# Thirteen weight chunks of a decoder's expert pass multiplied in float32 as they land

## The chip, the cores and the metric

One Trainium2 chip; the kernel runs as one program on eight of its cores, without exchange between them. Each core has TensorE (PE), VectorE (DVE), ScalarE (ACT), GpSimd (POOL) and the sync engine (SP), which issues nearly all transfers. The metric is the device time of the slowest core in microseconds. The time before is 2153.77 us, the median of 3 runs (2152.83 to 2157.1).

## The reference

A hybrid decoder trunk of 2 layers on 512 tokens of width 1024. Layer 0: short convolution, expert layer, gated embedding. Layer 1: dilated window attention on a shared K/V, expert layer, gated embedding. The expert layer (PEER) is what matters here:

```python
q = (hf @ w_q).reshape(n_tok, PEER_HEADS, 2, PEER_HALF)
sub = jnp.einsum('thpc,hpkc->thpk', q, sub_keys)
top_s, top_i = lax.top_k(sub, PEER_TOPK)              # 16 of 128 keys, twice for each of 8 heads
...                                                   # 16 best of the 256 sums: expert_idx, gates
act = jnp.einsum('cd,ced->ce', xb, u[idx])
a = g * jax.nn.gelu(act, approximate=False)
y = jnp.einsum('ce,ced->cd', a, v[idx])               # 128 of 16384 experts for each token
```

All of it is in float32, and the results are compared with that.

## The kernel before, in words

Each core computes 128 own tokens of the output. In layer 0 it also carries the tokens that its attention will look at (320 columns, three tiles); in layer 1 only its own 128 (`OWN`, one tile, `span.by_rows` is true). Nothing is gathered: a core multiplies its tokens with all 16384 experts of `peer_u`, applies gelu, multiplies with a gate that is zero for experts that a token didn't pick, and multiplies the result with all of `peer_v`. Each table is 64 MB and is streamed from HBM in 64 chunks of 128x2048 float32 (1 MB).

**Chunks in halves.** The kernel multiplies float32 data in parts: ACT makes `hi`, the chunk cast to a reduced type (F32R) (`split_hi`, L217 to 226), DVE makes `lo` = raw - `hi` (`split_lo`, L228 to 237), and PE sums three products, hi x hi, hi x lo and lo x hi (`three`, L253 to 257). Raw chunks land in five slots (`raw`, `RAW` = 5). SP loads chunk k + 5 (`load_chunk`, L200) once the `lo` of chunk k is made, as the raw slot is free then; its queue runs in order. `hi` and `lo` have three slots each in the changed pass: `split_hi(k)` waits until PE has ended chunk k - 3, and so does `split_lo(k)`. Chunk 0 of a pass is split by the pass before (`led`), and the pass over peer_u splits chunk 0 of peer_v as its chunk 64 and loads the first five raw chunks of peer_v (`self.load_chunk(sp, k + RAW, ...)` at the end of the loop at L835).

**The changed pass** is `expert_acts` (L740) of the second layer, `by_rows`: the tokens' halves `h_hi` and `h_lo` (128x128 blocks) are the stationary operand and 512 columns of the chunk the moving one. A chunk is four blocks of 512 columns, 12 matmuls (L1086 to 1098); two chunks make one bank of 4x128 experts by 128 tokens. Four engines run their lists in an order written out by hand:

- PE: for each k `products(k)`; after even chunks 2n a `turn_rows(n - 2)`, four transposes of a finished row of gelus (L1077 to 1084); from chunk 41 on also `quads(j)`, which build the gates of 8 tokens from one-hot rows (L1106 to 1120, plain float32 matmuls of 128 columns).
- ACT: for k from 0 to 39: on odd k `gelu_rows(k)` (waits for the end of chunk k, writes a slot of `act_rows`, L883 to 892); on even k `turned_out_rows(k)` (waits for the turn behind chunk k, L894 to 903); then `split(k + 3)`. From k = 40 on `one_hot` and `gates_out` stand between as well, and the split is that of k + 4.
- DVE: for k from 0 to 39 `low(k + 2)` (the `lo`), then the part of the router that has its place at k: `H` = 40 chunks for 8 parts, so one at k = 0, 5, 10, ..., 35 (top 16 of the halves, twice; the sums; `locate`, whose result POOL looks up, L697). From k = 40 on `low(k + 3)`, the one-hot rows `hot_rows`, and the products of gates and gelus (`gates_met`, `acts_met`).
- `act_rows` has `ROWS` = 3 slots: gelu n waits for the turn of n - 3.

A barrier ends the pass; then `expert_sum` (L1153) streams peer_v with the same helpers and `SP` goes on from chunk 5 of it. The other passes (queries, attention, convolution, layer 0) use the same helpers with other shapes.

Of the kernel before, what the change touches and what calls it, by code (L numbers as in the profile page):

```python
# [113 lines left out]
class Kernel:  # L114
    def __init__(self, nc, ctx, a):
# [14 lines left out]
        self.lo_of = []  # L130
        for name in ("turned_done", "turned_out", "rows_done", "rows_out", "ring_stored0", "ring_stored1", "ring_stored2",
                     "quad_done", "quad_out", "hot1_ready_act", "hot2_ready", "gates_stored0",
                     "gates_stored1", "ys_done", "at_scores", "at_masked", "at_w_turned", "at_w_out", "at_values",
                     "at_out", "at_weights"):
            self.counter(name, CREDITS)
# [28 lines left out]
    def begin(self, total, more, ctx, tag, slots=(2, 2), pool=()):  # L164

        self.slots, self.total, self.more = slots, total, bool(more)
        if slots[0] > 2:
            self.hi_more = self.tensor(f"w_hi_{tag}", [P, slots[0] - 2, CHUNK], F32R, ctx)  # L170
        if slots[1] > 2:
            self.lo_more = self.tensor(f"w_lo_{tag}", [P, slots[1] - 2, CHUNK], F32R, ctx)
        for k in range(len(self.lo_of) - self.chunks, total + self.more):
            e = int(k in pool)
            self.lo_counts[e] += 1
            self.lo_of.append((self.lo_ready[e], self.lo_counts[e]))

    def end(self):

        self.first_slots = tuple(self.slot(part, self.total) for part in range(2))  # L180
        assert max(self.first_slots) < 2
        self.led = int(self.more)
        self.chunks += self.total

    def slot(self, part, k):


        slots, first = self.slots[part], self.first_slots[part]
        step = -1 if slots == 3 and first == 1 else 1
        return (first + step * k) % slots  # L190

    def hi(self, k):
        n = self.slot(0, k)
        return self.split_hi_kept[:, n, :] if n < 2 else self.hi_more[:, n - 2, :]

    def lo(self, k):
        n = self.slot(1, k)
        return self.split_lo_kept[:, n, :] if n < 2 else self.lo_more[:, n - 2, :]
# [17 lines left out]

    def split_hi(self, act, used, k):  # L217
        if k < self.led:
# [4 lines left out]
        if k >= self.slots[0]:  # L223
            products, per = used
            act.wait_ge(products.sem, products.base + (k + 1 - self.slots[0]) * per)
        act.activation(self.hi(k), self.raw[:, c % RAW, :], ACT.Copy).then_inc(self.hi_ready, 1)  # L226

    def split_lo(self, eng, k, used=None):  # L228
        if k < self.led:
            return  # L230
        c = self.chunks + k
        if used and k >= self.slots[1]:

            products, per = used
            eng.wait_ge(products.sem, products.base + (k + 1 - self.slots[1]) * per)
        eng.wait_ge(self.hi_ready, c + 1)
        eng.tensor_tensor(self.lo(k), self.raw[:, c % RAW, :], self.hi(k).bitcast(F32), ALU.subtract).then_inc(self.lo_of[c][0], 1)  # L237

    def chunk_split(self, pe, k):

        pe.wait_ge(*self.lo_of[self.chunks + k])
# [498 lines left out]
    def expert_acts(self, layer, span, h_hi, h_lo, u_src, sub, v_src, ring, weighed):  # L740
# [26 lines left out]
        LAG, ROWS = 2, 3  # L767
# [25 lines left out]
        with ExitStack() as ctx:  # L793
            t = lambda n, s, dt=F32: self.tensor(f"{n}{layer}", s, dt, ctx)
            self.begin(total, True, ctx, f"pu{layer}", slots)
# [36 lines left out]
            with self.nc.Block() as block:  # L832
# [142 lines left out]
                def _(dve):  # L975
# [17 lines left out]
                    for k in range(ahead):  # L993
                        low(k)
                    for k in range(H):
# [79 lines left out]
                def _(pe):  # L1075
# [10 lines left out]
                    def products(k, after=lambda b: None):  # L1086
# [4 lines left out]
                        hi, lo = self.hi(k), self.lo(k)  # L1091
                        n = k // 2
                        if k % 2 == 0 and n >= 2:

                            pe.wait_ge(rows_ready.sem, rows_ready.base + n - 1)
                        for kk in range(DK // 2):
                            w, d = slice(kk * 512, (kk + 1) * 512), k % 2 * (DK // 2) + kk
                            last = self.three(pe, bank[n % 2][:], h_hi[:, d, :], h_lo[:, d, :], hi[:, w], lo[:, w],
                                              d == 0, d == DK - 1)
# [43 lines left out]
            for s, n in ((done, per_chunk * total), (out, fours_copied(fours) if span.by_rows else outs * stores),  # L1143
                         *((ring_sem[r], 0 if span.by_rows else 16 * len(range(r, stores, RING))) for r in range(RING)),
                         (four_met, fours_met(fours) if span.by_rows else 0), (quad_met, nq if span.by_rows else 0), (rows_ready, turned_fours), (four_turned, turned_fours),
                         (routed, 1), (exped, 1), (gated, 1), (turned_n, 3), (turned_out, 3),
# [849 lines left out]
```

## Time and profile before

| | |
|---|---|
| median of 3 runs | 2153.77 us (2152.83 to 2157.1) |
| profiled execution | 2136.75 us |
| its span, slowest core (7) | 2135.0 us; all cores 2124.0 to 2135.0 |
| busy in the span | PE 1904.4 (89%), DVE 1377.2 (65%), ACT 1040.8 (49%), POOL 58.3 (3%) |
| DMA | 429.20 MB, mean 201 GB/s |
| mean granted clock | 0.953 to 0.959 |

Times in the trace are microseconds from the start of the span; the profiled execution is one execution, told with its own time, and the span is what its slowest core took from first to last instruction. PE is the matmul side of TensorE, PEld its weight loads, which run beside it. L237 is line 237 of the kernel; a helper's line stands for all passes that call it, so tile names (`acc_pu`, `w_hi_pu`) and stretches of time are used to tell them apart. "w_hi_pu" is the third slot of `hi` in this pass. A matmul's duration includes its way through the array, so the distance between starts, not the duration, is what it costs in a row.

### The profile page before, as it was taken

The numbers are of one execution on the slowest core, as the hardware profiler recorded it, in microseconds if no ns is written. First come the engines' busy times: TensorE is split into PE (matmuls) and PEld (weight loads), VectorE is DVE, ScalarE is ACT, GpSimd is POOL, SyncE is SP. The second block draws the span as 40 slices with busy tenths as digits, with TensorE's granted clock in tenths as the row PEclk, the third lists the DMA queues.
The fourth block names the chain that finished last, engine by engine and source line by source line (L and its number), as shares of the span: only waits on it lengthen the run. The fifth ranks groups of instructions, "written<-read, shape, count | busy, mean of one in ns | idle before, by whom it ended". The sixth has DMA issues, their size and how long they took to land. (4 is left out here: it accounts for less than half of the span.)

```text
span 2135.0 us, 27916 instructions; the slowest of 8 cores (2124.0 to 2135.0 us)
## 1 busy us (share of the span) xinstructions
PE 1904.4 (89%) x11108; PEld 1739.3 (81%) x11108; DVE 1377.2 (65%) x2326; ACT 1040.8 (49%) x1249; POOL 58.3 (3%) x51
## 2 busy tenths in 40 slices
PE   5977999999999995999999997796767888989996
PEld 4976999999999995999999996575545667777774
DVE  2263379898766653555455534546857889998885
ACT  4333353434777652333333323424546657767774
POOL 0000000001000000000000000000200101000000
PEclk9998999999999997999999998898899989999998
DMA  6223346565566678777777723134166776669994
GB/s 198 99 98 103 136 144 217 195 202 172 190 224 215 235 248 254 233 243 236 238 241 239 261 99 106 70 119 150 67 208 228 276 245 235 226 217 344 340 345 144
DMA packets 108016, 429.20 MB, mean 201 GB/s; under 512 B 8816, under 2 KB 64112, under 8 KB 65392
## 3 DMA queue, kind: packets, MB, share of 16 engines
q1 hardware_dynamic: 89040, 385.48, 53.2%
q10 hardware_dynamic: 18848, 41.95, 5.5%
q8 instruction: 88, 1.44, 0.3%
q14 instruction: 40, 0.33, 0.1%
HBM read 384.94 MB, written 42.47 MB: 200 GB/s over the span
## 5 line engine op out<-in xcount | busy, mean ns | idle before, releaser
L237 DVE TENSOR_TENSOR w_lo<-raw,w_hi 128x2048 fp32r<-128x2048 f32 x236 | 574.6, 2437 | 423.2 <-ACT w_hi L226 386.2
L226 ACT ACTIVATE w_hi<-raw 128x2048 fp32r<-128x2048 f32 x236 | 452.0, 1915 | 354.1 <-PE y L257 195.7
L257 PE MATMUL acc_pu<-h_hi_p,w_lo 128*128 128x320 f32 x1024 | 316.3, 309 | 0.0
L255 PE MATMUL y<-a_hi,w_hi 128*128 128x320 f32 x688 | 215.1, 313 | 26.9 <-DVE a_lo L1270 19.0
L255 PE MATMUL acc_pu<-h_hi_p,w_hi 128*128 128x320 f32 x688 | 215.0, 313 | 1.6 <-PEq L591 1.6
L256 PE MATMUL y<-a_lo,w_hi 128*128 128x320 f32 x688 | 214.7, 312 | 0.0
L257 PE MATMUL y<-a_hi,w_lo 128*128 128x320 f32 x688 | 214.5, 312 | 0.0
L256 PE MATMUL acc_pu<-h_lo_p,w_hi 128*128 128x320 f32 x688 | 212.8, 309 | 0.0
L257 PEld LDWEIGHTS acc_pu<-h_hi_p,w_lo 128*128 128x128 f32 x1024 | 192.3, 188 | 0.0
L879 ACT ACTIVATE acts_ring<-acc_pu 128x320 f32<-128x320 f32 x128 | 56.2, 439 | 225.0 <-PE acc_pu L257 212.2
L255 PEld LDWEIGHTS y<-a_hi,w_hi 128*128 128x128 f32 x688 | 131.1, 191 | 27.4 <-issue 19.2
L237 DVE TENSOR_TENSOR w_lo_v<-raw,w_hi_v 128x2048 fp32r<-128x2048 f32 x42 | 96.3, 2292 | 76.4 <-ACT w_hi_v L226 76.0
L226 ACT ACTIVATE w_hi_v<-raw 128x2048 fp32r<-128x2048 f32 x42 | 80.5, 1917 | 107.3 <-PE y L257 92.1
L256 PEld LDWEIGHTS y<-a_lo,w_hi 128*128 128x128 f32 x688 | 131.1, 191 | 0.0
L257 PEld LDWEIGHTS y<-a_hi,w_lo 128*128 128x128 f32 x688 | 131.0, 190 | 0.0
L255 PEld LDWEIGHTS acc_pu<-h_hi_p,w_hi 128*128 128x128 f32 x688 | 129.3, 188 | 2.0 <-issue 1.7
L256 PEld LDWEIGHTS acc_pu<-h_lo_p,w_hi 128*128 128x128 f32 x688 | 129.3, 188 | 0.0
L1024 DVE TENSOR_SCALAR hot<-iota,picks_turned 128x128 f32<-128x128 f32 x448 | 120.3, 352 | 0.0
L1119 PE MATMUL quad<-hot 128*128 128x128 f32 x896 | 110.7, 276 | 7.9 <-issue 7.1
L1119 PEld LDWEIGHTS quad<-hot 128*128 128x128 f32 x896 | 106.9, 191 | 12.5 <-issue 10.2
L255 PE MATMUL acc_pu<-h_hi_p,w_hi_pu 128*128 128x320 f32 x336 | 105.1, 313 | 0.0
L257 PE MATMUL y<-a_hi,w_lo_v 128*128 128x320 f32 x336 | 103.9, 309 | 0.0
(352 smaller groups left out, 4045.1 us busy)
## 6 DMA issues: line engine op xcount, KB each, us to landing
raw<-in_peer_u SPq DMA_DIRECT2D x128, 1024.0 KB, 6.4
raw<-in_peer_v SPq DMA_DIRECT2D x128, 1024.0 KB, 10.8
expert_acts<-acts_ring ACTq DMA_DIRECT2D x64, 320.0 KB, 3.8
expert_gates<-sub ACTq DMA_DIRECT2D x10, 2048.0 KB, 9.1
a_raw<-expert_acts SPq DMA_DIRECT2D x15, 1280.0 KB, 8.5
a_gate<-expert_gates SPq DMA_DIRECT2D x15, 1280.0 KB, 15.7
raw<-in_peer_wq SPq DMA_DIRECT2D x16, 1024.0 KB, 7.3
raw<-in_a_w_in SPq DMA_DIRECT2D x12, 1024.0 KB, 6.2
```

The costliest lines, as they stand in the source:

```text
L226: act.activation(self.hi(k), self.raw[:, c % RAW, :], ACT.Copy).then_inc(self.hi_ready, 1)
L237: eng.tensor_tensor(self.lo(k), self.raw[:, c % RAW, :], self.hi(k).bitcast(F32), ALU.subtract).then_inc(self.lo_of[c][0], 1)
L255: pe.matmul(out, lhi, rhi, start=first, stop=False)
L256: pe.matmul(out, lhi, rlo, start=False, stop=False)
L257: return pe.matmul(out, llo, rhi, start=False, stop=last)
L879: act.activation(ring[:, k % RING, b * W:(b + 1) * W], bank[n % 4][:, 0:W], ACT.Gelu).then_inc(out.sem, 1)
L1024: placed = dve.tensor_scalar(oh2[:, q % OHS, r, :], self.iota[:], turned[:, 1, t2:t2 + 1], turned[:, 2, t2:t2 + 1], ALU.is_equal, ALU.mult)
L1119: last = pe.matmul(token, oh1[:, q % OHS, r, :], oh2[:, q % OHS, r, :], start=True, stop=True)
```

## The change

Of the 64 chunks of the second layer's pass over peer_u thirteen are `whole`: k = 3, 7, ..., 39 (ten) and 47, 55, 63. For these ACT casts nothing and DVE subtracts nothing; PE waits for the raw chunk and multiplies it as float32 with `h_whole` (h_hi + h_lo, made once by DVE behind its first two `low`), one matmul for each 512 columns and not three. A whole chunk's raw slot is free when PE has ended the chunk. The slots of `hi` and `lo` go round over the split chunks alone, three as before, so chunk k waits for the third split chunk ahead of it. `act_rows` has two slots and not three. The counts of `hi_ready` are kept in a list, as chunks are left out. Other passes have no whole chunks.

```diff
--- before.py
+++ after.py
@@ -128,6 +128,7 @@
         self.lo_of = []
+        self.hi_of = []
         for name in ("turned_done", "turned_out", "rows_done", "rows_out", "ring_stored0", "ring_stored1", "ring_stored2",
                      "quad_done", "quad_out", "hot1_ready_act", "hot2_ready", "gates_stored0",
                      "gates_stored1", "ys_done", "at_scores", "at_masked", "at_w_turned", "at_w_out", "at_values",
@@ -161,23 +162,29 @@
 
 
 
-    def begin(self, total, more, ctx, tag, slots=(2, 2), pool=()):
-
+    def begin(self, total, more, ctx, tag, slots=(2, 2), whole=(), used=None):
 
 
         self.slots, self.total, self.more = slots, total, bool(more)
+        self.whole = frozenset(whole)
+        self.split_ks = [k for k in range(total + self.more) if k not in self.whole]
         if slots[0] > 2:
             self.hi_more = self.tensor(f"w_hi_{tag}", [P, slots[0] - 2, CHUNK], F32R, ctx)
         if slots[1] > 2:
             self.lo_more = self.tensor(f"w_lo_{tag}", [P, slots[1] - 2, CHUNK], F32R, ctx)
         for k in range(len(self.lo_of) - self.chunks, total + self.more):
-            e = int(k in pool)
-            self.lo_counts[e] += 1
-            self.lo_of.append((self.lo_ready[e], self.lo_counts[e]))
+            if k in self.whole:
+                products, per = used
+                self.hi_of.append(None)
+                self.lo_of.append((products.sem, products.base + (k + 1) * per))
+                continue
+            self.lo_counts[0] += 1
+            self.hi_of.append(self.lo_counts[0])
+            self.lo_of.append((self.lo_ready[0], self.lo_counts[0]))
 
     def end(self):
 
-        self.first_slots = tuple(self.slot(part, self.total) for part in range(2))
+        self.first_slots = tuple(self.slot(part, len(self.split_ks) - self.more) for part in range(2))
         assert max(self.first_slots) < 2
         self.led = int(self.more)
         self.chunks += self.total
@@ -186,15 +193,19 @@
 
 
         slots, first = self.slots[part], self.first_slots[part]
-        step = -1 if slots == 3 and first == 1 else 1
-        return (first + step * k) % slots
+        if slots < 3:
+            return (first + k) % slots
+        places = [first, 1 - first, 2]
+        if (len(self.split_ks) - self.more) % 3 == 2:
+            places = [first, 2, 1 - first]
+        return places[k % 3]
 
     def hi(self, k):
-        n = self.slot(0, k)
+        n = self.slot(0, self.split_ks.index(k))
         return self.split_hi_kept[:, n, :] if n < 2 else self.hi_more[:, n - 2, :]
 
     def lo(self, k):
-        n = self.slot(1, k)
+        n = self.slot(1, self.split_ks.index(k))
         return self.split_lo_kept[:, n, :] if n < 2 else self.lo_more[:, n - 2, :]
 
     def load_chunk(self, sp, k, src):
@@ -214,31 +225,37 @@
             for k in range(min(RAW, src.shape[0])):
                 self.load_chunk(sp, done + k, src[k])
 
+    def slot_free(self, eng, part, k, used):
+
+        n = self.split_ks.index(k) - self.slots[part]
+        if used and n >= 0:
+            products, per = used
+            eng.wait_ge(products.sem, products.base + (self.split_ks[n] + 1) * per)
+
     def split_hi(self, act, used, k):
-        if k < self.led:
+        if k < self.led or k in self.whole:
             return
 
         c = self.chunks + k
         act.wait_ge(self.raw_landed[c % RAW], 16 * (c // RAW + 1))
-        if k >= self.slots[0]:
-            products, per = used
-            act.wait_ge(products.sem, products.base + (k + 1 - self.slots[0]) * per)
+        self.slot_free(act, 0, k, used)
         act.activation(self.hi(k), self.raw[:, c % RAW, :], ACT.Copy).then_inc(self.hi_ready, 1)
 
     def split_lo(self, eng, k, used=None):
-        if k < self.led:
+        if k < self.led or k in self.whole:
             return
         c = self.chunks + k
-        if used and k >= self.slots[1]:
-
-            products, per = used
-            eng.wait_ge(products.sem, products.base + (k + 1 - self.slots[1]) * per)
-        eng.wait_ge(self.hi_ready, c + 1)
+        self.slot_free(eng, 1, k, used)
+        eng.wait_ge(self.hi_ready, self.hi_of[c])
         eng.tensor_tensor(self.lo(k), self.raw[:, c % RAW, :], self.hi(k).bitcast(F32), ALU.subtract).then_inc(self.lo_of[c][0], 1)
 
     def chunk_split(self, pe, k):
 
-        pe.wait_ge(*self.lo_of[self.chunks + k])
+        c = self.chunks + k
+        if k in self.whole:
+            pe.wait_ge(self.raw_landed[c % RAW], 16 * (c // RAW + 1))
+        else:
+            pe.wait_ge(*self.lo_of[c])
 
     def ahead(self, total, lead, follow):
 
@@ -764,7 +781,7 @@
         pairs_at = lambda k: [j for j in range(pairs) if pair_place[j] == k]
 
         fours = total // 2
-        LAG, ROWS = 2, 3
+        LAG, ROWS = 2, 2
         done, out = c("turned_done"), c("turned_out")
         rows_ready, four_turned = c("acts_gelu"), c("acts_turned")
         per_chunk = 1 if span.by_rows else 2
@@ -792,7 +809,10 @@
         acts, gates = self.acts, self.gates
         with ExitStack() as ctx:
             t = lambda n, s, dt=F32: self.tensor(f"{n}{layer}", s, dt, ctx)
-            self.begin(total, True, ctx, f"pu{layer}", slots)
+            whole = [k for k in range(total) if k < H and k % 4 == 3 or k >= H and k % 8 == 7] if span.by_rows else []
+            self.begin(total, True, ctx, f"pu{layer}", slots, whole, (done, per_chunk))
+            h_whole = t("h_whole", [P, DK, P]) if span.by_rows else None
+            h_made = c("h_whole_made")
             best = t("best", [P, units, TOPK])
             picks = t("picks", [P, 2, units * TOPK])
             act_rows = t("act_rows", [P, ROWS, 4 * NKEY]) if span.by_rows else None
@@ -992,6 +1012,8 @@
 
                     for k in range(ahead):
                         low(k)
+                    if span.by_rows:
+                        dve.tensor_tensor(h_whole[:], h_hi[:].bitcast(F32), h_lo[:].bitcast(F32), ALU.add).then_inc(h_made.sem, 1)
                     for k in range(H):
                         low(k + ahead)
                         for n in parts_at(k):
@@ -1088,15 +1110,21 @@
                             self.turned_chunk(pe, bank, h_hi, h_lo, lambda n: W, done, out, k, after)
                             return
                         self.chunk_split(pe, k)
-                        hi, lo = self.hi(k), self.lo(k)
                         n = k // 2
                         if k % 2 == 0 and n >= 2:
 
                             pe.wait_ge(rows_ready.sem, rows_ready.base + n - 1)
+                        if k in self.whole:
+                            pe.wait_ge(h_made.sem, h_made.base + 1)
                         for kk in range(DK // 2):
                             w, d = slice(kk * 512, (kk + 1) * 512), k % 2 * (DK // 2) + kk
-                            last = self.three(pe, bank[n % 2][:], h_hi[:, d, :], h_lo[:, d, :], hi[:, w], lo[:, w],
-                                              d == 0, d == DK - 1)
+                            if k in self.whole:
+                                last = pe.matmul(bank[n % 2][:], h_whole[:, d, :], self.raw[:, (self.chunks + k) % RAW, w],
+                                                 start=d == 0, stop=d == DK - 1)
+                            else:
+                                hi, lo = self.hi(k), self.lo(k)
+                                last = self.three(pe, bank[n % 2][:], h_hi[:, d, :], h_lo[:, d, :], hi[:, w], lo[:, w],
+                                                  d == 0, d == DK - 1)
                         last.then_inc(done.sem, 1)
                         for b in range(2):
                             after(b)
@@ -1143,7 +1171,7 @@
             for s, n in ((done, per_chunk * total), (out, fours_copied(fours) if span.by_rows else outs * stores),
                          *((ring_sem[r], 0 if span.by_rows else 16 * len(range(r, stores, RING))) for r in range(RING)),
                          (four_met, fours_met(fours) if span.by_rows else 0), (quad_met, nq if span.by_rows else 0), (rows_ready, turned_fours), (four_turned, turned_fours),
-                         (routed, 1), (exped, 1), (gated, 1), (turned_n, 3), (turned_out, 3),
+                         (h_made, 1 if span.by_rows else 0), (routed, 1), (exped, 1), (gated, 1), (turned_n, 3), (turned_out, 3),
                          (located, groups), (absed, pairs), (hot1_act, pairs), (hot1_dve, pairs), (hot2, nq),
                          (quad, nq), (quad_out, nq),
                          *((g_stored[r], 0 if span.by_rows else 16 * len(range(r, W // GT, 2))) for r in range(2))):
```

## Rows read from the trace of the kernel before

**Rows 1.** Stretch: its us; busy us of PE, PEld, DVE, ACT, POOL; PEclk, DMA, GB/s.

```profile
1621.30:1760.00 138.70, 114.63 (x485) 90.61 (x485) 117.30 (x247) 85.57 (x69) 6.55 (x1) 0.93 0.75 259
1760.00:1898.30 138.30, 124.25 (x668) 102.57 (x667) 136.30 (x232) 103.25 (x174) 6.54 (x1) 0.98 0.64 227
1899.00:2090.00 191.00, 181.93 (x749) 138.39 (x750) 161.40 (x96) 137.08 (x95) 0.00 (x0) 0.99 0.97 330
```

**Rows 2.** Timeline of ACT, 1655 to 1675 us: start, length, instruction, [idle before, releaser].

```profile
1660.56 0.60 ACT L892 ACTIVATE act_rows<-acc_pu 128x512 f32<-128x512 f32 x1 [0.39 <-PE acc_pu L257]
...
1663.79 0.60 ACT L903 ACTIVATE weighed<-acc_pu 128x512 f32<-128x512 f32 x1 [0.83 <-PE acc_pu L1083]
1664.29 1.91 ACT L226 ACTIVATE w_hi<-raw 128x2048 fp32r<-128x2048 f32 x1
```

**Rows 3.** Groups of instructions, each form apart, 1621 to 1899 us: busy, mean | idle.

```profile
L226 ACT ACTIVATE w_hi<-raw 128x2048 fp32r<-128x2048 f32 x43 | 82.2, 1911 | 0.4 <-PEq L591 0.4
...
L237 DVE TENSOR_TENSOR w_lo_pu<-raw,w_hi_pu 128x2048 fp32r<-128x2048 f32 x21 | 48.2, 2298 | 7.6 <-ACT w_hi_pu L226 7.6
...
L1119 PE MATMUL quad<-hot 128*128 128x128 f32 x256 | 32.8, 279 | 7.1 <-issue 7.1
```

**Rows 4.** Timeline of DVE, 1643 to 1653 us.

```profile
1645.68 0.87 DVE L635 MAX8 vals<-sub 128x8 f32<-128x128 f32 x4
...
1650.37 2.27 DVE L237 TENSOR_TENSOR w_lo_pu<-raw,w_hi_pu 128x2048 fp32r<-128x2048 f32 x1
```

**Rows 5.** Timeline of PE, 1652 to 1673 us: the starts of chunks 8 and 13.

```profile
1652.69 0.50 PE L255 MATMUL acc_pu<-w_hi_pu,h_hi_p 128*128 128x512 f32 x1 [2.98 <-DVE w_lo_pu L237]
...
1672.29 0.50 PE L255 MATMUL acc_pu<-w_hi,h_hi_p 128*128 128x512 f32 x1 [2.55 <-DVE w_lo L237]
```

**Rows 6.** Waits of PE in the head: total, times, longest.

```profile
PE acc_pu L255 <- DVE w_lo L237: 18.5, 7, 5.3
...
PE acc_pu L255 <- DVE w_lo_pu L237: 5.5, 2, 3.0
```

**Rows 7.** Busy time of each engine as in rows 1, and granted clock, behind gap and without.

```profile
1672.00:1676.00 4.00, 3.71 (x16) 3.03 (x17) 4.00 (x3) 0.78 (x3) 0.00 (x0) 1.00 0.42 102
1733.00:1740.00 7.00, 6.68 (x20) 5.28 (x21) 4.67 (x3) 0.51 (x2) 0.00 (x0) 0.56 0.78 222
```

**Rows 8.** Timeline of PE, 1659 to 1664 us.

```profile
1659.66 0.40 PE L255 MATMUL acc_pu<-w_hi,h_hi_p 128*128 128x512 f32 x1
...
1662.93 0.39 PE L257 MATMUL acc_pu<-w_hi,h_lo_p 128*128 128x512 f32 x1
1663.16 0.60 PE L1083 MATMUL acc_pu<-ident,act_rows 128*128 128x128 f32 x4
1663.51 0.47 PE L255 MATMUL acc_pu<-w_hi_pu,h_hi_p 128*128 128x512 f32 x1
```

**Rows 9.** Timeline of PE: plain float32 matmuls of the attention and of the quads.

```profile
1534.74 1.67 PE L1783 MATMUL s<-kT,qT_all 128*128 128x256 f32 x6
...
1837.81 1.06 PE L1119 MATMUL quad<-hot 128*128 128x128 f32 x8
```

**Rows 10.** Instructions of line 1783 on PE: duration in ns, least, median, most.

```profile
L1783 PE MATMUL s<-kT,qT_all x48: 379/432/737, 1522.8 to 1544.2; 128*128 128x320 f32 x32, 128*128 128x256 f32 x16
```

**Rows 11.** DMA issues of 1621:1900 and of 1900:2090: KB each, median us to landing.

```profile
raw<-in_peer_u SPq DMA_DIRECT2D x59, 1024.0 KB, 6.4
...
raw<-in_peer_v SPq DMA_DIRECT2D x59, 1024.0 KB, 10.7
raw<-in_ple_wg SPq DMA_DIRECT2D x4, 1024.0 KB, 11.1
```

**Rows 12.** Timeline of queue SP, 1890 to 1903 us.

```profile
1891.21 0.33 SPq L206 DMA_DIRECT2D raw<-in_peer_v  x1
...
1900.93 0.33 SPq L206 DMA_DIRECT2D raw<-in_peer_v  x1
```

**Rows 13.** Waits in the tail, 1760 to 1899 us: total, times, longest.

```profile
ACT hot L917 <- PE quad L1119: 11.9, 13, 2.1
```

## The prediction

> **What bounds the kernel now.** I began with the busy time of each engine in stretches of the second layer's expert block [rows 1]. The changed pass runs from 1621.3 us (chunk 0 starts on PE) to 1898.3; I cut it at 1760.0, where chunk 35 starts. In the first half (the head, chunks 0 to 34) no engine is full: PE 114.6 of 138.7 us, DVE 117.3, DMA 0.75. In the second (the tail) DVE is busy for 136.3 of 138.3 us: it is the bound. In the pass over peer_v that follows DMA is at 0.97, and the change touches no part of it.
>
> The head is a ring with too little slack. ACT's order shows it [rows 2]: the gelu at 1660.56 and the copy at 1663.79 both wait for PE, and the cast comes behind them (1664.29). In front of every split(k + 3) stands an instruction that waits for PE to end chunk k, so a cast starts 0.5 us (k odd: gelu) or 1.0 us (k even: turn, then copy) after that end. With a cast of 1.91 us and a subtract of 2.3 [rows 3], chunk k + 3 is ready 4.8 or 5.3 us after done(k), while PE has two more chunks, 6 us, as cover. Eight times in the pass DVE puts a part of the router between. One such place [rows 4]: router from 1645.68 on, next subtract only at 1650.37; and PE stands idle for 2.98 us before chunk 8 at 1652.69 [rows 5]. These waits of PE add up to 18.5 + 5.5 = 24 us in nine gaps in the head, the longest 5.3 us [rows 6]. A gap costs more than itself: over 1733 to 1740 the granted clock is 0.56, nearly all at 1.2 and not 2.4 GHz; over 1672 to 1676 it is 1.00 [rows 7].
>
> **The price of a chunk on PE.** From the matmul at 1659.66 to the one at 1662.93 [rows 8] are 14 steps, 0.233 us each; the twelve of a chunk in halves make 2.80 us. A turn of four puts 0.35 us between (1663.16 to 1663.51) [rows 8], and the restart behind it takes it to some 0.44. A pair of chunks is 6.0 us. Full float32 at 128x512 is nowhere in the trace, but narrower ones are. The 256 records of L1119 [rows 3] stand for 32 quads x 4 = 128 matmuls: one float32 matmul leaves two. The six records of L1783 that begin at 1534.74 (one head: two of 256 columns, four of 320) take 1.67 us [rows 9], the last 0.43 [rows 10]: 1.24 us for 1472 columns, 0.84 ns a column, 0.431 us at 512, 0.862 for both. The eight at 128 columns take 1.06 [rows 9], the last 0.28 [rows 3]: 0.87 ns a column, 0.90 us. Four such matmuls make a whole chunk 3.45 to 3.6 us. I take 3.45, from the wider rows: +0.64 (at most +0.8) over 2.80.
>
> The Trainium skill, FP8 and Floating Point Precision, section TensorE Precision Notes, gives true FP32 four passes. As an estimate from it, a whole chunk would be 4 x 4 x 0.233 = 3.73 us, +0.93, and the head's gain 2.3 us smaller; the rows at 256 and 320 columns speak for less.
>
> **The head, chunks 0 to 34.** Before, 138.7 us. Bare work is 35 x 2.80 + 16 turns x 0.44 = 105.0; the other 33.7 are the 24 of waits and 9.7 of low clock and restarts. After the change chunks 3, 7, ..., 31 are whole: 8 x 0.64 = +5.1. What stays of the gaps, with part m between low(5m + 2) and the next low, and t = 0 at done(5m - 1):
> - m = 1 and 4: low(7) and low(23) are gone. For m = 4 the part ends at 9.3, the subtract of 24 at 11.5, and PE, with whole chunk 23 in its cover, wants it at 12.7; m = 1 starts a subtract earlier still. Both gaps (3.0 at chunk 8) go.
> - m = 2 and 6: the split chunk behind the part is still first; the whole one in the cover (11, 31) gives only its 0.64. 2.55 at chunk 13 [rows 5] becomes 1.9, the other 1.8.
> - m = 5: low(27) is gone, so the part comes a chunk earlier against PE: 5.3 becomes 1.6.
> - m = 3: some 1.5 stay at 18; the second gap, at 19, goes, as 19 is whole.
> - m = 0: the gap at chunk 3 goes, 0.5 may come at chunk 4.
> That is 7.3, say 8. The wait ahead of chunk 1 stays, 1.3. The h_whole add is new on DVE ahead of lo(2). The trace has no tensor_tensor of this shape; 128x2048 takes 2.3 us [rows 3], so 1.2 for 1024 columns, of which 0.4 shows (0 to 1.2), as lo(2) has 0.8 us in hand. Of the 9.7 of low clock, which follows the gaps, I keep 4 (2 to 8). Sum: 105.0 + 5.1 + 8 + 1.3 + 0.4 + 4 = 123.8, a gain of 14.9.
>
> **The tail.** DVE is full, so it goes by DVE's work. The subtracts of 39, 47, 55 and 63 go (35's lies ahead of the cut): 4 x 2.2 us, the pitch of two in a row, is 8.8. PE's own work is 29 chunks x 2.80 + 14 turns x 0.44 + 256 quad records x 0.11 = 116, with 5 x 0.64 = 119, below 138.3 - 8.8 = 129.5. So the +0.64 is hidden here by DVE, and 8.8 is the gain; 0 if a wait takes its place.
>
> **Costed at nothing.** ACT's 13 casts (24.8 us): ACT is at 85.6 and 103.3 [rows 1], so its freed time lies beside PE's and DVE's. Act rows: gelu n now waits for turn n - 2, not n - 3; PE issues that turn behind chunk 2n, and gelu n waits for chunk 2n + 1 anyway. Without that cover a turn of 0.44 us would show at each of the 32. PE's wait for h_made: met by 1627, asked for at chunk 3. Queue SP: a whole chunk frees its raw slot at done(k) and no longer when its subtract ends. In the head that was about done(k - 3) + 5, so it is 4 us later, and the loads of k + 6 and k + 7 stand behind it. Issued at T = done(k), the load of k + 5 lands at T + 6.4 [rows 11]; its cast can't start before done(k + 2), T + 6. The next two follow at 3.03 us (63 loads in 191 us of the peer_v pass [rows 1, 11]), for casts due at T + 9.2 and T + 12.7. And PE wants chunk k + 5 only at T + 12.7, which leaves 2 us more. The mean of 3.5 us a chunk is above 3.03.
> Chunk 63 is whole, so the last early load of peer_v goes out at 1898.3 and not at 1891.21 [rows 12]. SP's next load comes at 1900.93 only [rows 12], and DMA has room there: 0.5 us, 0 to 3.
>
> **Sum.** -14.9 - 8.8 + 0.5 = -23.2 us. It is made against the profiled execution, 2136.75 us (span 2135.0), so 2113.6. The median of the runs shown is 2153.77, 17 us above that execution; the same difference from it gives 2131 us.
>
> **The rivals.**
> 1. The tail gives nothing: with fewer subtracts the ring of cast, gelu, one-hot and quads bounds it. For it: ACT waits 11.9 us for quads there [rows 13]. Against it: DVE idles for only 2 us in all. -14.9 + 0.5 is 2139 us.
> 2. The head keeps its low clock and more of its gaps (13 and not 8), as a late subtract moves the next: -5.9 there, -14.2 with the tail, 2140 us, and with part of rival 1 up to 2147.
> 3. Slower: the held raw slots. done(k) gates SP and three loads go out together, on all cores. Cast and subtract need 4.2 us, so a raw chunk must be there by T + 8.5. In the peer_v pass, with several queued, a load takes 10.7 us [rows 11]. Were it 13 us here, PE would wait 4.5 us for each of the head's eight whole chunks: +36 against -23.2, 2167 us. It decides from 11.4 us to landing on (8 x 2.9 = 23.2). Against it: DMA at 0.75 and 6.4 us now.
> 4. The change doesn't do on PE what I priced: at 512 columns a float32 matmul costs double, 1.7 us. A whole chunk is then +4.0: the head loses 12 where it gained 14.9, and the tail, with PE at 116 + 20, gains 2: 2163 us. The near-straight line through 128, 256 and 320 columns speaks against it.
>
> **How the numbers follow.** Forecast 0.70 (own range 2122 to 2138, from the bounds on clock, gaps, add and the last load); rival 1 0.11; rival 2 0.08; rival 3 0.05; rival 4 0.02; a mixture of 3 or 4 with the gain that ends near zero 0.04. About 0.2% (4.3 us) is what a measurement of this kernel can tell from no change. Faster: 0.70 + 0.11 + 0.07 = 0.88; same 0.04 + 0.01 = 0.05; slower 0.07. The range reaches from 2120, where all of the head's gaps and low clock go (-34), to 2145 in rival 2.
>
> **What would show it.** For a whole chunk eight records 0.43 us apart. The pass 23 us shorter, 15 of it before chunk 35 starts; PE's waits for w_lo in the head near 9 us; its granted clock 0.96 or more; DVE still full in the tail; the peer_v pass as long as before. I am wrong by rival 3 if casts wait for DMA in the head, by rival 4 if PE is full there, by rival 1 if DVE idles in the tail.

## The result, and the profile after

The changed kernel takes 2131.66 us (median of 6 runs, 2127.66 to 2139.22), the kernel before 2156.57 (6 runs); the ratio is 0.9888 with a 95% interval of 0.9869 to 0.9908, 24 us less. 2131 us was forecast, with a range of 2120 to 2145. Some executions of every kernel here take some per cent longer, with a lower granted clock on one die; the medians and ratios below leave them out.

The profiled execution after took 2129.62 us, only 7 less than the profiled one of before, and that difference must not be read as the change. On its slowest core, 4, the pass began at 1630.2 us; before it began at 1621.3 on core 7 and 1617.4 on core 4. What lies ahead of the pass is untouched and differs from execution to execution and core to core. So the stretches are compared, each from its own start. A chunk's start is found in PE's timeline by counting its records, 12 for a chunk in halves and 8 for a whole one. The same two stretches as in [rows 1], head and tail (stretch: its us; busy us of PE, PEld, DVE, ACT, POOL; PEclk, DMA share, GB/s), core 4, then the pass over peer_v:

```profile
1630.20:1756.40 126.20, 118.73 (x452) 84.47 (x453) 97.94 (x239) 69.66 (x60) 6.56 (x1) 0.92 0.87 283
1756.40:1887.50 131.10, 124.84 (x645) 98.96 (x644) 126.67 (x228) 95.92 (x170) 6.59 (x1) 0.97 0.71 233
...
1892.00:2083.00 191.00, 184.16 (x755) 138.15 (x756) 160.93 (x94) 135.98 (x94) 0.00 (x0) 1.00 0.99 337
```

And core 7, the one of [rows 1]:

```profile
1628.60:1751.10 122.50, 116.68 (x453) 83.22 (x454) 98.57 (x239) 69.17 (x60) 6.55 (x1) 0.94 0.84 296
1751.10:1881.30 130.20, 122.81 (x644) 96.54 (x644) 126.30 (x228) 95.90 (x170) 6.57 (x1) 0.99 0.66 230
```

The head is 122.3 to 127.6 us over the eight cores (138.7 to 141.2 before), the tail 130.0 to 131.4 (137.6 to 137.9). These lengths end with the start of the tail's last matmul; the windows above and in [rows 1] end up to 0.4 us later. DVE's work in the head fell from 117.3 us to 98, and in the tail from 136.3 to 126 or 127: the subtracts that are gone.

A whole chunk in PE's timeline, core 7 (start, length, instruction):

```profile
1652.44 3.60 PE L1122 MATMUL acc_pu<-raw,h_whole 128*128 128x512 f32 x8
1655.47 0.80 PE L272 MATMUL acc_pu<-w_hi,h_hi_p 128*128 128x512 f32 x1
1656.11 0.40 PE L273 MATMUL acc_pu<-w_lo,h_hi_p 128*128 128x512 f32 x1
```

Eight records. The next chunk's first product shows its start early, at 1655.47, but its second comes at 1656.11; less one step of 0.233 that gives 3.44 us for the whole chunk. 3.45 was the price.

What PE waited for in the head, core 4 (total, times, longest), where [rows 6] had 24 us in nine gaps, and where ACT's casts waited for transfers:

```profile
PE acc_pu L272 <- DVE w_lo L250: 5.9, 5, 1.5
...
PE acc_pu L272 <- DVE w_lo_pu L250: 1.6, 2, 1.3
```

```profile
ACT w_hi L242 <- DMA raw<-in_peer_u: 2.2, 3, 1.1
ACT w_hi_pu L242 <- DMA raw<-in_peer_u: 2.0, 2, 1.3
```

Transfers of the head, core 4 (KB each, median us to landing), against 6.4 in [rows 11]:

```profile
raw<-in_peer_u SPq DMA_DIRECT2D x35, 1024.0 KB, 9.8
```

Seven short gaps are left, 7.5 us. A load now takes 9.8 us to land on this core, nearer to the 11.4 of the third rival than to the 6.4 that I had used, and casts do wait for it, 4.2 us in five places. Core 4 is the worst: on the others the median is 8.0 to 8.9 us, and casts wait for at most 0.9 us in all.

The granted clock is what came out otherwise. In the head it is 0.92 and 0.94 on these two cores against 0.93 before, and 0.96 on one core of the eight only. Three stretches of core 4, and one between:

```profile
1644.00:1658.00 14.00, 13.69 (x51) 10.05 (x51) 12.14 (x36) 7.80 (x7) 0.00 (x0) 0.81 0.80 250
1673.00:1687.00 14.00, 12.46 (x47) 9.09 (x46) 8.81 (x20) 7.31 (x6) 0.00 (x0) 0.81 1.00 335
1705.00:1719.00 14.00, 14.00 (x51) 9.98 (x50) 11.46 (x35) 7.25 (x8) 0.00 (x0) 0.81 0.92 300
1722.00:1744.00 22.00, 20.78 (x84) 14.27 (x82) 17.53 (x47) 12.74 (x11) 0.00 (x0) 1.00 0.99 315
```

The clock of 1.2 GHz (0.50) behind the gaps is nearly gone: 17 to 21 us of each head before, at most 3.4 now. In its place stand stretches granted 0.81, while PE is busy for 12.5 to 14.0 of 14 us; they are 25 to 57 us of the head, on all eight cores. The kernel before had them in its own profile on cores 4 to 7, 5 to 15 us of the head. One of them, core 4:

```profile
1644.50:1650.50 6.00, 3.40 (x15) 2.48 (x13) 6.00 (x29) 4.80 (x4) 0.00 (x0) 0.81 0.73 238
```

Whether they belong to the change was one of the questions of the experiments.

### The profile page after: what moved, and what is told of

It reads as the page before. It is cut to its first block and busy times, and to the rows that moved or that the text cites. A ratio compares the mean times of both kernels' runs of the same rounds, so it can differ in the third digit from the quotient of the medians.

```text
span 2127.7 us, 27775 instructions; the slowest of 8 cores (2104.8 to 2127.7 us)
## 1 busy us (share of the span) xinstructions
PE 1923.5 (90%) x11056; PEld 1741.3 (82%) x11056; DVE 1348.6 (63%) x2314; ACT 1016.9 (48%) x1236; POOL 58.3 (3%) x51
## 5 line engine op out<-in xcount | busy, mean ns | idle before, releaser
L250 DVE TENSOR_TENSOR w_lo<-raw,w_hi 128x2048 fp32r<-128x2048 f32 x227 | 550.9, 2429 | 446.2 <-ACT w_hi L242 406.0
L242 ACT ACTIVATE w_hi<-raw 128x2048 fp32r<-128x2048 f32 x227 | 434.3, 1914 | 364.4 <-PE y L274 196.0
L273 PE MATMUL acc_pu<-h_lo_p,w_hi_pu 128*128 128x320 f32 x336 | 105.0, 313 | 0.0
```

The lines of the kernel that those rows point to most:

```text
L273: pe.matmul(out, lhi, rlo, start=False, stop=False)
```

## The experiments

Lengths of head and tail, read as above, over the eight cores of the profiled execution. In brackets are cores that stand apart. Those of the held slots' head, of the last row's head and of the two act rows' tail had 94 to 138 us at 0.81. The others had more time at 0.50 than the rest of their row (before and the two act rows' head 20.5 us and not 17.1, float32 on PE 27.3 and not 23.9), and core 4 of before 15 us at 0.81 besides. For e2, e5 and e10 their one profiled execution is all that there is to compare, so their totals are left out and the stretches are read.

| kernel | head, us | tail, us |
|---|---|---|
| before | 138.7 to 138.9 (141.2) | 137.6 to 137.9 |
| changed | 122.3 to 127.6 | 130.0 to 131.4 |
| changed, again (e9) | 122.2 to 125.2 | 130.0 to 131.5 |
| held slots only (e1) | 141.7 to 142.3 (144.8, 146.1) | 137.6 to 138.8 |
| add only (e10) | 141.2 to 142.2 | 137.6 to 138.0 |
| float32 on PE, halves made all the same (e2) | 144.3 to 144.5 (148.0) | 139.2 to 140.6 |
| thirteen subtracts left out (e3) | 120.9 to 124.7 | 129.6 to 131.1 |
| whole in the head alone (e4) | 120.8 to 124.7 | 135.3 to 136.8 |
| two act rows, nothing else (e5) | 138.7 to 138.9 (141.0, 141.2) | 137.9 to 138.0 (140.9) |
| behind the parts (e6) | 116.1 to 118.6 | 130.0 to 131.3 |
| behind the parts, tail every fourth (e7) | 116.2 to 120.7 | 127.0 to 127.4 |
| every fourth to the end (e8) | 122.3 to 124.5 | 127.2 to 128.5 |
| e7 with the add first (e11) | 116.8 to 118.5 (125.6) | 127.0 to 127.3 |

**Held slots alone (e1).** All chunks go in halves.

```diff
-            sp.wait_ge(*self.lo_of[c - RAW])
+            sp.wait_ge(*self.free_at.get(c - RAW, self.lo_of[c - RAW]))   # done(k) for the thirteen
```

> All 64 chunks go in halves; only the raw slots of the thirteen are held until PE has ended the chunk. (h_whole is still made, and act rows have two slots.) Theory (gaps of the ring, DVE in the tail): the loads have time in hand, so head 139 us (138.7 before, up to 140), tail 138, total within 3 us of the kernel before. Rival, held slots: each held chunk delays casts, the head longer by 5 to 30 us, and casts that wait for DMA.

The total is not told from before (ratio 0.9987, 0.9949 to 1.0025), but the head is 3.0 us longer, 141.7, where my theory had 139, 140 at most. Core 1 of before and of this kernel, the head; then PE's start of chunk 3 on core 1 of before, on core 4 of before, and on core 1 of this kernel:

```profile
1613.80:1752.50 138.70, 114.13 (x484) 89.97 (x485) 117.29 (x247) 85.55 (x69) 6.54 (x1) 0.94 0.75 261
```

```profile
1612.60:1754.30 141.70, 114.62 (x483) 90.32 (x484) 118.43 (x248) 85.85 (x69) 6.57 (x1) 0.94 0.72 257
```

```profile
1627.17 0.50 PE L255 MATMUL acc_pu<-w_hi,h_hi_p 128*128 128x512 f32 x1 [3.27 <-DVE w_lo L237]
```

```profile
1630.80 0.50 PE L255 MATMUL acc_pu<-w_hi,h_hi_p 128*128 128x512 f32 x1 [3.28 <-DVE w_lo L237]
```

```profile
1627.12 0.50 PE L273 MATMUL acc_pu<-w_hi,h_hi_p 128*128 128x512 f32 x1 [3.86 <-DVE w_lo L251]
```

From chunk 0 that is 13.35 us before and 14.49 now, at a place where no slot has been held yet: chunk 3 is the first. And chunk 4 starts 2.7 us later than before, since the clock is low behind the gap. The three chunks 3, in the same order:

```profile
1627.10:1630.00 2.90, 2.83 (x12) 2.34 (x13) 2.90 (x3) 0.00 (x0) 0.00 (x0) 1.00 0.40 121
```

```profile
1630.70:1635.20 4.50, 4.40 (x12) 3.49 (x13) 4.45 (x3) 0.00 (x0) 0.00 (x0) 0.62 0.78 284
```

```profile
1627.10:1631.50 4.40, 4.38 (x12) 3.46 (x13) 4.37 (x2) 0.00 (x0) 0.00 (x0) 0.61 0.00 0
```

It isn't the longer gap that brings this: core 4 of before has it behind a gap of 3.28 us, where core 1 with 3.27 has none. Casts that wait for DMA add up to 0.2 us in core 1's head. On core 6 they add up to 4.1 us, and its head is 141.7 us too, so the slack takes up such waits in this kernel:

```profile
ACT w_hi L243 <- DMA raw<-in_peer_u: 3.9, 3, 1.9
...
ACT w_hi_pu L243 <- DMA raw<-in_peer_u: 0.2, 1, 0.2
```

So it looked like the add and not the slots, which the next run was made for.

**The add alone (e10).** The changed kernel with an empty list of whole chunks.

```diff
-            whole = [k for k in range(total) if k < H and k % 4 == 3 or k >= H and k % 8 == 7] if span.by_rows else []
+            whole = [] if span.by_rows else []
```

> No whole chunk, no held raw slot; h_whole is made and not used, act rows have two slots. It splits the +3.0 us that the head had with held slots. Theory (the add delays lo(2), and the low clock behind the longer first gap does the rest; holding is free): head 141.7 to 142.2 us as with held slots, +3. Rival (holding costs): head 139.1 or 139.9, the add's 0.4 to 1.2 alone.

141.2 to 142.2: the same 3 us without a held slot, and on core 1 the same steps as in e1 to 0.1 us, up to the start of chunk 19. Holding costs nothing that can be seen in a kernel in halves. Of the 3 us, 1.14 are the add itself (13.35 to 14.49). The rest is where the low clock falls, and the add isn't needed for that: core 4 of before has a head of 141.2 us, and two cores of e5, which has no add either, have 141.0 and 141.2. They are three of sixteen cores, though, and with the add all sixteen of e1 and e10 have 141.2 or more. That the add moves the low clock to places where it costs more is likely, and not shown. Core 1:

```profile
1616.70:1758.90 142.20, 115.36 (x485) 90.85 (x485) 118.48 (x248) 85.47 (x69) 6.57 (x1) 0.93 0.72 255
```

**Float32 on PE with the halves made all the same (e2).** As e1, and PE's branch for whole chunks is taken for the thirteen.

```diff
-                            if k in self.whole:
+                            if k in held:        # halves are made by ACT and DVE and not used
                                 last = pe.matmul(bank[n % 2][:], h_whole[:, d, :], self.raw[...], ...)
```

> PE multiplies the thirteen in float32 and their raw slots are held, but ACT and DVE make their halves all the same (unused). So the cost side of the change alone. Theory: +0.64 us a whole chunk on PE, of which those that lie in the cover of a router part (7, 11, 15, 27, 31) only eat up a gap: head +2 us (3, 19, 23), at most +5; tail, bound by DVE, +0 to +1; total +2 to +6 us. Rival, PE is what counts: +8.3 us or more. Rival, the gain comes from the float32 path of PE itself: faster than before.

Its profiled execution took 2164.49 us. The head is 144.4, 2.2 to 3.2 over the two runs with the add and not the 5.1 of eight whole chunks: the cover takes the rest. The tail is 139.7, 1.8 longer, where 0 to 1 was expected. So PE's price is not all hidden there although DVE seems full. Head and tail together are 7.5 us longer than before, over the 2 to 6 that I expected for the total; some 3 of them come with the add, which I hadn't priced. Core 1, head and tail:

```profile
1615.90:1760.40 144.50, 122.25 (x453) 85.02 (x454) 118.91 (x248) 85.52 (x69) 6.56 (x1) 0.92 0.71 252
1760.40:1900.30 139.90, 125.38 (x645) 97.03 (x644) 136.04 (x232) 103.14 (x174) 6.57 (x1) 0.99 0.61 213
```

**The subtracts alone (e3).** For the thirteen DVE makes no `lo`; ACT casts them, and PE waits for the cast and takes `hi` in its place, so the small part of these weights is left out. The slots of `lo` go round the other chunks alone, as in the changed kernel; in the trace of before DVE waits for no slot in the head.

```diff
-        if k < self.led or k in self.whole:
+        if k < self.led or k in self.no_lo:
             return                                  # split_lo
-                                hi, lo = self.hi(k), self.lo(k)
+                                hi = self.hi(k)
+                                lo = hi if k in self.no_lo else self.lo(k)
```

> Left out: DVE's subtract for the thirteen chunks. ACT casts them, PE makes three products in halves with hi in the place of lo (so the small part of these weights is missing from the result). The gain side on DVE alone, without float32. Theory: head 120 us (118 to 124), tail 130 (129 to 131), total 24 to 30 us below the kernel before. Rival, ACT's freed casts make the gain: head near 135 or more, tail 138. Of the clock: if stretches at 0.81 come from PE running denser they are here too; if from float32 matmuls they are not.

Ratio to before 0.9852 (0.9763 to 0.9941). ACT still has all its casts (85.6 us), and the gain is there: it comes from DVE. Core 1:

```profile
1612.50:1737.10 124.60, 112.23 (x483) 89.08 (x484) 98.47 (x239) 85.60 (x69) 6.54 (x1) 0.95 0.86 294
1737.10:1867.00 129.90, 120.27 (x666) 100.17 (x665) 127.98 (x228) 103.33 (x174) 6.59 (x1) 1.00 0.67 236
```

The head of 124.6 on most cores is above the 118 to 124 that I gave it: without the longer whole chunks in the cover more waits stay, 12.4 us (9.5 + 2.9). It is no shorter than with float32 on PE, so PE's longer chunks cost the changed head nothing on balance. No core has a stretch at 0.81 in the pass.

**Whole in the head alone (e4).** The list is `[k for k in range(H) if k % 4 == 3]`.

> Whole chunks only at 3, 7, ..., 39; the tail's 47, 55, 63 go in halves. Theory (tail goes by DVE's subtracts, 2.2 us each): head as in the changed kernel (122 to 127 us by core), tail 6.6 us longer than its 130 to 131, so 137; total 17 us below the kernel before. Rival, the tail is bound by the ring or PE and the three don't matter: tail 131. The last early load of peer_v is early again: pass over peer_v starts as before, no change in its length.

Ratio 0.9869 (0.9748 to 0.9991). The head is that of the changed kernel; the tail is 5.1 us longer than there (136.0 against 130.9, means over the cores), for three subtracts of 2.2. So the tail goes by DVE, as forecast, but at 1.7 us a chunk and not at 2.2. Core 7:

```profile
1617.10:1739.30 122.20, 113.02 (x453) 80.02 (x454) 98.00 (x239) 69.72 (x60) 6.59 (x1) 0.99 0.85 293
1739.30:1876.30 137.00, 124.97 (x658) 100.94 (x657) 132.79 (x231) 101.24 (x173) 6.57 (x1) 0.98 0.65 230
```

In the head PE waits 9.1 us (6.9 + 2.2 in the waits), the clock is 0.99, and no core has a stretch at 0.81, though the chip is that of e1.

**Two act rows (e5).** The kernel before with `LAG, ROWS = 2, 2`.

> The kernel before with two slots of act rows and nothing else changed. Theory (the turn that is waited for comes before the chunk that is waited for anyway): head 138.7 us, tail 137.9, as before. Rival, the slot is missed: a turn's 0.44 us or more at each of 32 gelus, the pass 5 us or more longer.

Head 138.7, tail 137.9 on five cores, as before to 0.1 us: the edit costs nothing. Three cores show a longer head or tail. Two of them (2 and 3) have 138 us at 0.81, nearly all in the tail, in a kernel that has neither float32 chunks nor a denser PE; the heads of 141.0 and 141.2 (cores 0 and 2) have 20.5 us at 0.50 and not 17.1.

**Whole chunks straight behind the router's parts (e6).** The list is `[k for k in range(total) if k < H and k % 5 == 3 or k >= H and k % 8 == 7]`.

> The head's whole chunks lie straight behind the router's parts (3, 8, 13, ..., 38: eight, not ten), the tail's stay at 47, 55, 63. Theory (gaps lie at 5m + 3): the gaps at 13, 18 and 33 go too, 2 us stay behind the longest part (m = 5) and 3 behind locate (m = 3), so head 119 to 122 us (122 to 125 in the changed kernel on a chip without stretches at 0.81), tail 130 to 132; total as the changed kernel or up to 4 us less. Rival (it is only the number of freed subtracts that counts): head 2 chunks fewer freed, so 4 us longer, 127.

Eight whole chunks in place of ten (in the head seven in place of eight), and a head 6 us shorter than with ten, shorter than expected too. Core 0, and what is left of PE's waits:

```profile
1610.90:1727.10 116.20, 110.20 (x457) 79.67 (x457) 102.37 (x241) 73.30 (x62) 6.58 (x1) 1.00 0.88 302
```

```profile
PE acc_pu L272 <- DVE w_lo_pu L250: 3.8, 2, 2.6
...
PE acc_pu L272 <- DVE w_lo L250: 2.1, 3, 1.4
```

DVE is busier than with every fourth whole (102.4 against 98 us), and the head is shorter. The place of the freed subtract counts for more here than the number. The longest wait that is left, 2.6 us ahead of chunk 20, is of another kind: POOL looks up what `locate` made, and the subtract that runs beside it takes 5.8 to 6.7 us and not 2.3, in this kernel as in the one before. Core 0:

```profile
1669.29 2.28 DVE L250 TENSOR_TENSOR w_lo<-raw,w_hi 128x2048 fp32r<-128x2048 f32 x1
...
1669.45 6.58 POOL L714 TENSOR_TENSOR hot<-hot,idxf 128x2048 f32<-128x2048 f32 x1 [129.55 <-DVE hot L706]
...
1672.36 5.81 DVE L250 TENSOR_TENSOR w_lo_pu<-raw,w_hi_pu 128x2048 fp32r<-128x2048 f32 x1 [0.79 <-ACT w_hi_pu L242]
```

Ratio to before 0.9886 (0.9808 to 0.9965).

**The same with every fourth whole in the tail (e7), and every fourth throughout (e8).** The conditions are `k < H and k % 5 == 3 or k >= H and k % 4 == 3`, and `k % 4 == 3`.

> As the one with whole chunks behind the parts, and in the tail every fourth chunk is whole (43, 47, 51, 55, 59, 63). Theory: three subtracts fewer in a tail bound by DVE, 6.6 us, until PE at some 121 us with its waits is next: tail 124 to 127, total 5 to 10 us below the changed kernel. Rival, PE and the ring bind the tail already at 130: tail 130 to 132.

> Every fourth chunk whole from 3 to 63 (sixteen). Theory: head as in the changed kernel, tail 124 to 127 us, total 4 to 7 us below the changed kernel.

Three more whole chunks shorten the tail by 3 us, half of the three subtracts: 127.0 to 127.4 in e7 and 127.2 to 128.5 in e8, at the end of what was expected or above. The head of e8 is that of the changed kernel, and its ratio to before is 0.9884 (0.9799 to 0.997). In e7's tail PE is busy for 122.9 of 127.2 us (core 2) and DVE for 120.7, so both are near full and more whole chunks would not pay much:

```profile
1739.20:1866.40 127.20, 122.94 (x637) 95.86 (x636) 120.70 (x225) 90.74 (x167) 6.58 (x1) 0.99 0.68 245
```

**The changed kernel again (e9)**, in the same rounds as e6 to e8.

> The changed kernel itself, for comparison on the same chip. Head 122 to 125 us, tail 130 to 131, 20 to 27 us below the kernel before. If the stretches at a granted clock of 0.81 that it had in its first profile belong to the change they are here again; if they belong to the chip they can be missing.

Ratio 0.9904 (0.9858 to 0.9949). Head and tail are as in the first profile, and no core has a stretch at 0.81. The clock is at 0.50 for at most 6.8 us of a head. Core 0:

```profile
1618.00:1742.10 124.10, 114.64 (x452) 81.22 (x453) 98.20 (x239) 69.42 (x60) 6.56 (x1) 0.97 0.86 293
```

The whole pass is 253.0 to 256.6 us on its cores and 243.6 to 247.7 in e7 (ratio to before 0.988, 0.9776 to 0.9985); the medians of the two are 2123.1 and 2113.88. By the pass e7 is 9 us faster than the change; the ratios of the totals, with their intervals, don't tell the two apart.

**The add first (e11).** e7 with the add in front of DVE's first subtract, where DVE waits 7.35 us for ACT.

```diff
+                    if span.by_rows:
+                        dve.tensor_tensor(h_whole[:], ..., ALU.add).then_inc(h_made.sem, 1)
                     for k in range(ahead):
                         low(k)
-                    if span.by_rows:
-                        dve.tensor_tensor(h_whole[:], ..., ALU.add).then_inc(h_made.sem, 1)
```

> The version with whole chunks behind the parts and every fourth in the tail, and the h_whole add put in front of DVE's first subtract, where DVE waits 7.35 us for ACT. Theory: the add is hidden, chunk 3 starts 0.4 us earlier, and with what follows from the smaller gap the head is 0.4 to 3 us shorter than with the add behind (116.2 to 120.7 by core): 114 to 118; tail 127; total 8 to 13 us below the changed kernel's 2124 of the same measure, some 30 to 36 below the kernel before. Rival: the first subtract is late by the add, no change or +1.

Chunk 4 starts 13.35 us after chunk 0 and not 14.49, so the add is hidden. But the head is 116.8 to 118.5 where e7 has 116.2 to 120.7. On cores 4 and 7 what was gained at the start was given back by chunk 21: on 7 in a longer wait behind `locate` (3.4 us ahead of chunk 20), on 4 in the low clock behind it. Ratio to before 0.9875 (0.981 to 0.9939). No gain can be shown.

## Why the prediction was right, and where a step of it was not

The total was forecast at -23.2 us. The ratio gives -24; the pass alone, the mean over the cores of head and tail, gives -15.0 - 6.9 = -21.9, which lies within the ratio's interval (-28.3 to -19.8). It came by the mechanisms given for it, and some sizes missed. That the total is met within 1 us is in part luck: the tail's term was 1.9 us too large, and in the head of the first profile more low clock than forecast stands against shorter waits. So is the 2131 for 2131.66, as the median before is 2156.57 with all runs in and not the 2153.77 that I started from.

- **What bounds.** Right. With DVE's subtracts alone gone the gain is there (e3), with PE's cost alone it isn't (e2), and neither slots nor act rows matter (e1, e10, e5).
- **The price on PE.** Right: 3.44 against 3.45 us. The records of the kernel before at 256 and 320 columns carried over to 512, at 0.43 us each. The Trainium skill, FP8 and Floating Point Precision, section TensorE Precision Notes, gives true FP32 four passes; the estimate made from that, 3.73 us, is 0.3 too high. Here a float32 matmul costs 0.86 us, 3.7 times the 0.233 between two products in halves.
- **The head.** -14.9 forecast; -11.2 to -16.5 by core. Its waits were put at 8 + 1.3 + 0.4 = 9.7 us and are 7.5 (core 4), 9.1 in e4. They are also where they were put. Ahead of chunks 4, 13, 18, 28 and 33 the prediction had 0.5, 1.9, 1.5, 1.6 and 1.8 us; core 4 of the changed kernel run again (e9), with no stretch at 0.81, has

```profile
1633.20 0.50 PE L272 MATMUL acc_pu<-w_hi,h_hi_p 128*128 128x512 f32 x1 [0.41 <-DVE w_lo L250]
...
1663.90 0.50 PE L272 MATMUL acc_pu<-w_hi,h_hi_p 128*128 128x512 f32 x1 [1.91 <-DVE w_lo L250]
...
1683.11 0.50 PE L272 MATMUL acc_pu<-w_hi_pu,h_hi_p 128*128 128x512 f32 x1 [1.99 <-DVE w_lo_pu L250]
...
1716.73 0.50 PE L272 MATMUL acc_pu<-w_hi,h_hi_p 128*128 128x512 f32 x1 [1.44 <-DVE w_lo L250]
...
1734.80 0.50 PE L272 MATMUL acc_pu<-w_hi,h_hi_p 128*128 128x512 f32 x1 [1.93 <-DVE w_lo L250]
```

  The low clock was put at 4 us. Taking bare work and waits from each head leaves 126.2 - 110.1 - 7.5 = 8.6 on core 4, and 122.2 - 110.1 - 9.1 = 3.0 in e4, where no core had 0.81. So "the low clock follows the gaps" holds for the sum of the 1.2 GHz (17 us of the head at 0.50 before, 3.4 on core 7 of e4), though not for each gap, and it left out the level of 0.81, which the profile of before has already. The granted clock of the head, 0.96 or more by the forecast, is 0.91 to 0.96 over the cores, and 0.97 to 0.99 in e9.
- **The add.** This step failed in size: 0.4 us forecast (0 to 1.2), 1.14 us measured. Chunk 4 starts at 14.49 in the changed kernel and at 13.35 where the add is hidden (e11), and in a kernel in halves it is the same at chunk 3. There the head is 3 us longer in all (e10). The slip of lo(2) was sized rightly (chunk 2 starts 0.44 us later), but what it starts was not: the part and the next subtract slip by nearly the whole 1.2 us. How much of it remains at the end of the head is not shown, as e11 gave no clearly shorter head.
- **The tail.** The bound was right, the term was too large: -8.8 forecast, -6.2 to -7.9 measured by core. That "the +0.64 is hidden here by DVE" is the step that missed. In e2 the five whole chunks there cost 1.8 us though DVE is at 136 of 140; in the changed tail DVE idles for 4.4 us of 131.1.
- **The held slots.** Right for a kernel in halves (e1, e10), and nearly right in the changed one. The time to landing that I had used, 6.4 us, was not that of the faster pass: 9.8 on core 4, 8.0 to 8.9 on the others, so the 11.4 us of rival 3 were nearer than I thought. In e9 it shows a little: on core 5 casts wait 6.9 us for DMA (5.9 + 1.0) and PE 10.7 for subtracts (8.4 + 2.3), on core 4 0.4 and 9.2 (6.9 + 2.3). Core 5 first, then core 4:

```profile
PE acc_pu L272 <- DVE w_lo L250: 8.4, 5, 2.9
...
ACT w_hi L242 <- DMA raw<-in_peer_u: 5.9, 6, 1.5
```

```profile
PE acc_pu L272 <- DVE w_lo L250: 6.9, 5, 1.9
...
ACT w_hi_pu L242 <- DMA raw<-in_peer_u: 0.4, 2, 0.2
```

- **The pass over peer_v.** 0.5 forecast. From its first product to its last it is 193.4 us before and 193.3 after in the mean over the cores, and 0.2 us more lie ahead of it.

Of the rivals, the first (the tail gives nothing), the third and the fourth are excluded by e4, e1 with e10, and the timeline of a whole chunk. The prediction's sign of the third, casts that wait for DMA in the head, did come on some cores, without the loss that it was to stand for. The second, a gain of 5.9 us in the head, is excluded by the 11.2 to 16.5; a little of it is true, the clock.

What stays open is the 0.81. It comes on some cores together, in kernels without the change (before, e5, e1) and with it, and is missing with it (e4, e9). So it isn't the change's doing alone; what brings it, and whether a denser PE makes it more frequent, is not settled.

## What to carry to other kernels

Where engines pass chunks round a short ring and one of them has long side jobs, relieve it of the chunk right behind each side job: eight freed subtracts in the right places gave more than ten at even distances. Take the price of an instruction that isn't in the trace from the starts of its narrower kin, and count how many records one of it leaves. In a stretch where one engine is full, divide the work that you take off it by more than one when the next engine is within a tenth: here some 80% came through, then half. And before a small edit is given a price, look at the length of the stretch on every core: here the place and the sum of the low clock alone made 2.3 us of a head, between cores of one and the same execution (e5).

## What was not expected of the hardware

The granted clock has a level of 0.81 beside 1 and 0.5, for up to 145 us in sum over a pass (e1 core 5; 138 in e5), on PE busy as well as on PE with gaps. It costs less than it looks, as a slower PE waits less for DVE. Core 7 of the changed kernel had it for 46 us of the pass, and its head was 122.4 us against 122.2 on a core that had none; PE waited 5.8 against 9.1 us. Core 4 of e1 had it for 126 us of its head, which was 146.1 us against 141.7 on core 1; PE waited 17.8 against 27.1 us.

The 0.50 behind a gap of PE isn't sure to come: behind the same wait of 3.3 us ahead of chunk 3, core 1 of before had the full clock and core 4 0.62 in the chunk that followed.

A subtract of 128x2048 on DVE beside POOL's look-up of the same shape took 5.8 to 6.7 us and not 2.3 (e6, before).
